# Modulation rows of two feed-forwards one by one at four places of a group, and S1's low part taken by VectorE from its PSUM copy

### What is the reference?

```
mod = (silu_c @ w_mod[l] + b_mod[l])[:, None, :]        # 6 x 1024 per layer
mod = (c_act @ w_ada[l] + b_ada[l]).reshape(b, N_SUB, 3, D_MODEL)

def swiglu(h, w_in, w_out):                             # 1024 -> 2 x 2816 -> 1024
    g, u = jnp.split(h @ w_in, 2, axis=-1)
    return (jax.nn.silu(g) * u) @ w_out

x = x + gt_f * rmsnorm(swiglu(h, w_ffn_in[l], w_ffn_out[l]), g_post_ffn[l])
```

### Which lines change?

The 40 rows of l1_ffn and of s_ffn1 are no longer taken in pairs at two places of each group. They go one by one, straight into their column of `modv_l`, at up to four places: group 0 has 0, 2, 0, 1 rows at places 0 to 3, group 1 has 0, 0, 0, 1, and groups 2 to 9 have 1, 2, 1 and g % 2. `mod_acc`, its copies and their semaphore go. The loads of the rows follow their use, up to three ahead (there are three slots, as before). In all three feed-forwards the low part of S1 moves from GpSimd to VectorE, which reads ScalarE's copy of S1 in PSUM bank 7 before S2 overwrites it; the order of the high parts on ScalarE has S1 ahead of S2. `seven_u` of hidden tile 0 moves ahead of S2 of tile 1. In group 0 the first of the four input sums moves ahead, with two rows; in group 1 the work on the first S2 and S4 moves into the output adds.

```diff
-    mod_acc = const("mod_acc", [8])
...
-    def mod_group(dve, c, count, dst, where, i, n, number):
-
-        p = TAIL + c - MOD_TAIL
-        first = c - tail_chunk(c) + MOD_TAIL
-        dve.wait_ge(mod_copied, number)
-        for j in range(count):
-            mod_block(dve, p + j, [mod_acc[:, j:j + 1]], where, i, n)
-        dve.wait_ge(mod_ops, mod_ops_before(p + count) + i * n)
-        nc.vector.tensor_copy(dst[:, bass.ds(c - first + i * n, count)], mod_acc[:, 0:count]).then_inc(mod_copied, 1)
+    ROW_COUNT = MOD_LAST - MOD_TAIL
+
+    def rows_of(g):
+        return (0, 2, 0, 1) if g == 0 else (0, 0, 0, 1) if g == 1 else (1, 2, 1, g % 2)
+
+    def rows_until(g, place):
+        return sum(sum(rows_of(x)) for x in range(g)) + sum(rows_of(g)[:place + 1])
+
+    def tail_rows(dve, f, g, place):
+
+        if not f["mods"]:
+            return
+        end = rows_until(g, place)
+        for r in range(end - rows_of(g)[place], end):
+            c = f["mods"] + r
+            col = tail_chunk(c) - MOD_TAIL
+            mod_block(dve, TAIL + c - MOD_TAIL, [modv_a[0][:, col:col + 1]], dump[:])
+
+    def load_rows(sp, f, loaded_to, used_to):
+
+        if not f["mods"]:
+            return loaded_to
+        end = min(used_to + TAIL_SLOTS, ROW_COUNT)
+        for r in range(loaded_to, end):
+            load_mod(sp, TAIL + f["mods"] + r - MOD_TAIL)
+        return max(loaded_to, end)
...
-    POOL_LOWS = [A11, S3, S1, A12, PARTS + A11, A22, S4, PARTS + S3, PARTS + S1, PARTS + A12, OUT_Q, OUT_Q + 1, PARTS + A22,
+    POOL_LOWS = [A11, S3, A12, PARTS + A11, A22, S4, PARTS + S3, PARTS + A12, OUT_Q, OUT_Q + 1, PARTS + A22,
                  PARTS + S4, OUT_Q + 2]
-    DVE_LOWS = [S2, PARTS + S2]
+    DVE_LOWS = [S1, S2, PARTS + S1, PARTS + S2]
     PE_ORDER = [A11, S2, S3, S1, A12, PARTS + A11, PARTS + S2, A22, S4, PARTS + S3, PARTS + S1, PARTS + A12, PARTS + A22, PARTS + S4]
     SLOT_ORDER = PE_ORDER[:12] + [OUT_Q, OUT_Q + 1] + PE_ORDER[12:] + [OUT_Q + 2, OUT_Q + 3]
-    HI_ORDER = [A11, S2, S3, S1, A12, PARTS + A11, A22, S4, PARTS + S2, PARTS + S3, PARTS + S1, PARTS + A12, OUT_Q, OUT_Q + 1,
+    HI_ORDER = [A11, S1, S2, S3, A12, PARTS + A11, A22, S4, PARTS + S1, PARTS + S2, PARTS + S3, PARTS + A12, OUT_Q, OUT_Q + 1,
                 PARTS + A22, PARTS + S4, OUT_Q + 2, OUT_Q + 3]
     FIRST_SEVEN, LAST_SEVEN = 2, NG - 2
...
-        nc.vector.tensor_tensor(lo, item_raw(c, k), hi.bitcast(F32), ALU.subtract).then_inc(q_low_dve, 1)
+        nc.vector.tensor_tensor(lo, down_bank(), hi.bitcast(F32), ALU.subtract).then_inc(q_low_dve, 1)
...
         if k in DVE_LOWS:
-            eng.wait_ge(q_low_dve, before_items(f, g, 2) + DVE_LOWS.index(k) + 1)
...
-        dve.wait_ge(in_full, m // 2 + 2)
-        nc.vector.tensor_tensor(out(0), quarter(0, 1), quarter(0, 0), ALU.subtract).then_inc(in_sums, 1)
+        if part == 0:
+            dve.wait_ge(in_full, m // 2 + 2)
+            nc.vector.tensor_tensor(out(0), quarter(0, 1), quarter(0, 0), ALU.subtract).then_inc(in_sums, 1)
+            return
...
-        for k in (PARTS + S2, PARTS + S3, PARTS + S1, PARTS + A12, OUT_Q, OUT_Q + 1):
...
+            for k in (S1, S2, S3):
...
     def seven_s2(dve, f, c, g, b):
         dve.wait_ge(act_copied, s1_copies(f, g, b))
         raw_there(dve, c + 2 * b)
+        item_low_dve(dve, f, c, g, PARTS * b + S1)
+        dve.wait_ge(q_low_dve, before_items(f, g, 4) + 2 * b + 1)
         y = down_bank()
...
+        tail_rows(dve, f, g, 0)
+        seven_u(dve, f, g, 0)
         seven_s2(dve, f, c, g, 1)
-        seven_u(dve, f, g, 0)
         item_low_dve(dve, f, c, g, PARTS + S2)
         seven_s4(dve, f, c, g, 1)
         seven_c22(dve, f, g, 0)
-        mods(0)
+        tail_rows(dve, f, g, 1)
         seven_u(dve, f, g, 1)
         seven_third(dve, f, g, 0)
         seven_hidden(dve, f, g, 0)
         ffn_hidden_lo(dve, f, 2 * g + 1, 0)
         seven_c22(dve, f, g, 1)
-        mods(1)
+        tail_rows(dve, f, g, 2)
         dve.wait_ge(out_free, f["free0"] + CREDIT + 8 * g)
         for n in range(3):
             add(n)
@@ -1487,8 +1507,10 @@
         seven_third(dve, f, g, 1)
         add(4)
         seven_hidden(dve, f, g, 1)
-        for n in range(5, KC):
-            add(n)
+        add(5)
+        tail_rows(dve, f, g, 3)
+        add(6)
+        add(7)
         ffn_hidden_lo(dve, f, 2 * g + 2, 0)
...
-            pool.wait_ge(q_low_pool, len(POOL_LOWS) * ((i - 2) // 2) + POOL_LOWS.index(PARTS * b + S1) + 1)
+            hi_there(pool, f, c, g - 1 if g > FIRST_SEVEN else LAST_SEVEN - SEVEN, PARTS * b + S1)
...
-            for k in (A11, S3, S1, A12, PARTS + A11):
+            for k in (A11, S3, A12, PARTS + A11):
                 item_low_pool(pool, f, c, g, k)
...
-            if f["mods"]:
-                m0, each, dst = f["mods"]
-                i, count = 0, each[part]
-                mod_group(dve, m0 + sum(each) * g + part * each[0], count, dst, dump[:], 0, 0,
-                          MOD_GROUPS * (f["index"] - 1) + 2 * g + part)
             if beside:
...
-            if f["index"] > 0 and g == FIRST_SEVEN - 1:
-                mods(g, 0, group)
...
+            first_direct, last_direct = (f["index"] > 0 and g == x for x in (0, FIRST_SEVEN - 1))
+            if first_direct:
+                in_sums_dve(dve, f, 0)
+                tail_rows(dve, f, g, 1)
             if last_direct:
                 in_sums_low(dve, f)
-                seven_s2(dve, f, c + 6, g + 1, 0)
-            else:
-                mods(g, 0, group)
-            if f["index"] > 0 and g == 0:
-                mods(g, 1, group)
+            mods(g, 0, group)
...
                 if last_direct and n == 2:
+                    seven_s2(dve, f, c + 6, g + 1, 0)
+                if last_direct and n == 4:
                     item_low_dve(dve, f, c + 6, g + 1, S2)
                     seven_s4(dve, f, c + 6, g + 1, 0)
+                if last_direct and n == 6:
+                    tail_rows(dve, f, g, 3)
...
-            if f["index"] > 0 and g == 0:
-                in_sums_dve(dve, f)
-                return
+            if first_direct:
+                in_sums_dve(dve, f, 1)
+                tail_rows(dve, f, g, 3)
...
-    l1_ffn = ffn("l1_ffn", (n_hi, n_lo), y1, mods=(MOD_TAIL, (2, 2), modv_a[0]))
-    s_ffn1 = ffn("s_ffn1", (n_hi, n_lo), y1, mods=(MOD_LAST, (2, 2), modv_a[0]))
+    l1_ffn = ffn("l1_ffn", (n_hi, n_lo), y1, mods=MOD_TAIL)
+    s_ffn1 = ffn("s_ffn1", (n_hi, n_lo), y1, mods=MOD_LAST)
...
+            rows_in = [0]
+
             def step(c, d, group):
                 g, _, i = group
                 if f["index"] > 0:
+                    used = {0: rows_until(g - 1, 3) if g else 0, 1: rows_until(g, 0), 2: rows_until(g, 1), 5: rows_until(g, 2)}
                     for j in range(6):
                         load_behind(sp, f, c + RING + j)
-                        if j in (1, 3):
-                            mods(g, j // 2, i)
+                        if j in used:
+                            rows_in[0] = load_rows(sp, f, rows_in[0], used[j])
...
-            dve.wait_ge(mod_copied, MOD_GROUPS)
```

More of the change, by code:

```diff
@@ L289, in write_program @@
     c_landed, cact_ready = sem("c_landed"), sem("cact_ready")
-    mod_copied = sem("mod_copied")
     n_pair = sem("n_pair")
@@ L1178, in item_low_dve @@
         hi, lo = slot_views(f, turn_of(g, k))
-        nc.vector.tensor_tensor(lo, item_raw(c, k), hi.bitcast(F32), ALU.subtract).then_inc(q_low_dve, 1)
+        nc.vector.tensor_tensor(lo, down_bank(), hi.bitcast(F32), ALU.subtract).then_inc(q_low_dve, 1)
     def low_there(eng, f, c, g, k):
         if k in DVE_LOWS:
-            eng.wait_ge(q_low_dve, before_items(f, g, 2) + DVE_LOWS.index(k) + 1)
+            eng.wait_ge(q_low_dve, before_items(f, g, 4) + DVE_LOWS.index(k) + 1)
         elif k in POOL_LOWS:
@@ L1230, in full_pool, with in_sums_dve @@
         nc.gpsimd.tensor_tensor(full_in[:, ks, :], n_hi[:, ks, :].bitcast(F32), n_lo[:, ks, :].bitcast(F32), ALU.add).then_inc(in_full, 1)
-    def in_sums_dve(dve, f):
+    def in_sums_dve(dve, f, part):
         m = 8 * (f["index"] - 1)
@@ L1381, in seven_act @@
         seven_first_copy(act, f, g, 0)
-        for k in (PARTS + S2, PARTS + S3, PARTS + S1, PARTS + A12, OUT_Q, OUT_Q + 1):
+        for k in (PARTS + S1, PARTS + S2, PARTS + S3, PARTS + A12, OUT_Q, OUT_Q + 1):
             item_hi(act, f, c, g, k)
@@ L1394, in seven_act @@
             down_copy(act, f, g + 1, 0)
-            for k in (S2, S3, S1):
+            for k in (S1, S2, S3):
                 ahead(k)
@@ L1422, in seven_s4 @@
         i = chunks_done(f, g, b)
-        dve.wait_ge(q_low_dve, before_items(f, g, 2) + b + 1)
+        dve.wait_ge(q_low_dve, before_items(f, g, 4) + 2 * b + 2)
         if i >= 1:
@@ L1452, in seven_hidden, with seven_dve @@
         nc.vector.tensor_tensor(c_bank(b), c_bank(b), f["silu"][:, m % 2, :], ALU.mult).then_inc(sem(f["tag"] + "_hid"), 1)
-    def seven_dve(dve, f, c, g, mods):
```

(23 more changed lines are left out.)

### Where does the old version spend its time?

The page is one execution under the profiler, slowest core; times in us unless marked ns, Lnnn a source line. Parts: engine busy times, 40 slices in busy tenths (PEclk is TensorE's granted clock), DMA queues, the critical chain, the costliest instruction groups (busy, mean ns, idle before and its releaser), DMA issues. The chain is left out here.

```text
span 2860.5 us, 45036 instructions
## 1 busy us (share of the span) xinstructions
PE 2717.4 (95%) x17456; PEld 2420.6 (85%) x17456; DVE 1810.1 (63%) x2959; ACT 1234.8 (43%) x2261; POOL 1570.1 (55%) x994
## 2 busy tenths in 40 slices
PE   8989999999999999998998998999999999999998
PEld 6778888788999899877888877888877788889998
DVE  6788766676776688477777577766544532354554
ACT  3267432232554367334444433343454753334442
POOL 1333545454666433467887368887433344368784
PEclk8999999999999999999999999999999999999999
DMA  5323554443775322333444134444222223123321
GB/s 233 107 45 115 210 195 174 151 154 111 238 242 176 126 60 46 111 118 112 166 165 155 67 118 151 146 151 159 93 77 96 88 89 101 61 81 108 107 96 67
DMA packets 103920, 362.43 MB, mean 127 GB/s; under 512 B 12449, under 2 KB 14625, under 8 KB 102305
## 3 DMA queue, kind: packets, MB, share of 16 engines
q1 hardware_dynamic: 103714, 359.63, 36.9%
HBM read 338.61 MB, written 2.10 MB: 119 GB/s over the span
## 5 line engine op out<-in xcount | busy, mean ns | idle before, releaser
L334 POOL TENSOR_TENSOR w_lo<-raw,w_hi 128x1024 fp32r<-128x1024 f32 x277 | 704.4, 2549 | 717.6 <-ACT w_hi L328 655.8
L328 ACT ACTIVATE w_hi<-raw 128x1024 fp32r<-128x1024 f32 x285 | 297.9, 1055 | 516.2 <-PE ps L357 478.1
L1169 POOL TENSOR_TENSOR w_lo<-raw,w_hi 128x512 fp32r<-128x512 f32 x234 | 338.9, 1465 | 126.0 <-ACT w_hi L1153 125.5
L357 PE MATMUL ps<-h_hi,w_hi 128*128 128x512 f32 (+1 forms) x1096 | 362.9, 346 | 9.2 <-DVE h_lo L633 4.4
L357 PE MATMUL ps<-ffn_hi,w_hi 128*128 128x512 f32 (+1 forms) x868 | 318.2, 367 | 55.2 <-DVE y L1464 33.5
L357 PE MATMUL ps<-h_lo,w_hi 128*128 128x512 f32 (+1 forms) x1096 | 356.4, 340 | 0.0
L357 PE MATMUL ps<-h_hi,w_lo 128*128 128x512 f32 (+1 forms) x1096 | 356.1, 340 | 0.0
L357 PE MATMUL ps<-n_hi,w_hi 128*128 128x512 f32 (+1 forms) x976 | 340.7, 349 | 10.4 <-DVE n_lo L891 9.5
L357 PE MATMUL ps<-n_hi,w_lo 128*128 128x512 f32 (+1 forms) x976 | 329.3, 337 | 0.0
L357 PE MATMUL ps<-n_lo,w_hi 128*128 128x512 f32 (+1 forms) x976 | 329.2, 337 | 0.0
L357 PE MATMUL ps<-ffn_lo,w_hi 128*128 128x512 f32 (+1 forms) x868 | 314.8, 363 | 0.0
(11 more groups left out here) (397 smaller groups left out, 7022.4 us busy)
## 6 DMA issues: line engine op xcount, KB each, us to landing
raw<-w_stream SPq DMA_DIRECT2D x441, 512.0 KB, 3.3
modraw<-mod_stream SPq DMA_DIRECT2D x102, 512.0 KB, 4.7
mod_extra<-mod_stream SPq DMA_DIRECT2D x74, 512.0 KB, 4.8
mod_pair<-mod_first SPq DMA_DIRECT2D x7, 1024.0 KB, 12.5
l_qs<-l_q_hi SPq DMA_DIRECT2D x32, 128.0 KB, 2.3
l_qs<-l_q_lo SPq DMA_DIRECT2D x32, 128.0 KB, 2.3
l_qs<-l_q_hi SPq DMA_DIRECT2D x16, 192.0 KB, 2.9
l_qs<-l_q_lo SPq DMA_DIRECT2D x16, 192.0 KB, 3.5
```

The source lines that it names most:

```text
L328: nc.scalar.activation(w_hi[:, c % RING, :], raw[:, c % RING, :], ACT.Copy).then_inc(hi_ready, 1)
L334: nc.gpsimd.tensor_tensor(w_lo[:, c % RING, :], raw[:, c % RING, :], w_hi[:, c % RING, :].bitcast(F32), ALU.subtract).then_inc(lo_ready, 1)
L357: mm = nc.tensor.matmul(out, w[a], x[b][:, off:off + n], start=first and i == 0, stop=last and i == 2)
L1169: ins = nc.gpsimd.tensor_tensor(lo, item_raw(c, k), hi.bitcast(F32), ALU.subtract)
```

### How long did it take before?

| | |
|---|---|
| time, median of 3 runs | 2858.51 us (2853.72 to 2858.6) |
| the profiled execution | 2862.7 us, its span 2860.5 us |
| TensorE matmul busy | 2717.4 us (95%) |
| VectorE busy | 1810.1 us (63%) |
| GpSimd busy | 1570.1 us (55%) |
| ScalarE busy | 1234.8 us (43%) |
| granted TensorE clock, mean | 0.981 of full speed |
| 1300 to 1620 us (l1_ffn) | PE busy 290.95 us, DVE 221.51 us, clock 0.99 |
| 1720 to 2000 us (s_ffn1) | PE busy 253.55 us, DVE 194.71 us, clock 0.96 |
| 2540 to 2800 us (s_ffn2) | PE busy 258.97 us, DVE 137.54 us, clock 1.00 |

### Faster or slower?

New time over old: 0.9767, so faster.

The changed kernel takes 2790.63 us (median of 4 runs, 2790.12 to 2792.66) against 2858.56 us before (4 runs, 2853.72 to 2859.78): a ratio of 0.9767, 95% interval 0.975 to 0.9784, 67.9 us less. The profiled execution has a span of 2788.3 us against 2860.5, 72.2 us less; the profiled one of before was among its longer runs. In the 20 further runs of the kernel before that stand beside the experiments it took 2846.4 to 2864.1 us, with a mean granted clock of 0.989 to 0.981; the four of the changed kernel lie within 2.6 us of each other, all at 0.987.

A forecast was written before the change was run, and what follows sets the result against it. TensorE was taken to bound the three feed-forwards, stopping for VectorE in l1_ffn and s_ffn1. Gains of 43.7 + 15 = 59 us less 8 us given back made 51 us less: 2807 us, range 2793 to 2828.

The forecast's parts named there:

- the price of TensorE's stops: In l1_ffn and s_ffn1, the 16 stops at output banks were counted at their own length, 43.7 us in all.
- 8 us given back: Rows kept, S1 subtractions added on VectorE, a row ahead of `seven_u`, S1 low ahead of S2: 0.5 us per group lost.
- TensorE stops once in each of 16 groups: In l1_ffn and s_ffn1's seven-product groups, TensorE stops for an output bank VectorE has not emptied, 43.7 us in all.
- The first add comes 2.6 us earlier or more: At VectorE's output adds, one row, no copy and early loads bring the first add some 2.6 us forward, the mean stall.
- the 4.6 us: VectorE's time from coming to the first row until the output adds; about 1.4 to 2 us were to stay.
- About 15 us more go in the first groups: Early groups lose rows ahead of the multiply; most of the adds' 7.8 + 6.9 us and `pair_u`'s 6.9 us should go.
- GpSimd's lighter load gains nothing: Taking work off GpSimd brings no time, since TensorE does not wait for it there.
- s_ffn2 stays the same: s_ffn2, which has no rows, should keep its time, VectorE being idle in most of a group.

### Why was the prediction wrong?

The prediction named the right place and the right way, but its sum, 51 us, was short of the measured 67.9 us, and its range ended at 2793 us, above the measured 2790.6. The step that failed is the price of TensorE's stops: it took the 16 of them at their own length, 43.7 us, and they were worth about 62. A second term, 8 us given back, was 0. Point by point:

- "TensorE stops once in each of 16 groups because VectorE, behind two rows and a copy, empties the output banks late; that goes, 43.7 us." Right as to the cause, and this is the main cause of the gain. After the change no such wait is left, and groups 3 to 9 of l1_ffn and s_ffn1 run at the 31.08 us of s_ffn2 (34.0 and more before). With the rows' part of the change alone, S1 left on GpSimd, the kernel took 2795.9 us against 2859.1.
- "The first add comes 2.6 us earlier or more, by the wait for data, the second row and the copy." Right, and each of the three has a share. Without the copy alone a group takes 32.9 us instead of 34.0 (2830.9 us in all), with the rows loaded early alone 32.8 (2841.3 us), and the changed kernel with again two rows ahead of the adds 31.6 to 31.9 (2803.3 us). One reading was off: the 4.6 us run from the start of the first row, and the wait of 1.65 us stands ahead of it, so VectorE spent 6.3 us at this place. The forecast said "or more" and did not suffer from it.
- "S1's low part and a row ahead of `seven_u` give back 0.5 us per group, 8 us." This term was mis-sized: it is 0. TensorE is busy for 217.6 of 217.6 us in groups 3 to 9, with the low part of S1 on VectorE as on GpSimd.
- What a stop costs. The prediction priced each stop at its own length. Here is the largest miss. In s_ffn1 before, TensorE's granted clock was 0.97 in seven groups, against 1.00 in l1_ffn with stops of nearly the same length, and they lasted 8.4 us longer; after the change both stretches have 1.00 and the same 217.6 us. In groups 2 to 9 of the two feed-forwards before, the clock fell to half, 1.2 of 2.4 GHz, for 27.2 us in seven stretches, of which TensorE was busy for 25.87. These are three of them: the stretch, its length, then busy us of PE, PEld (TensorE's weight loads), DVE, ACT and POOL, the granted clock as a share of 2.4 GHz, the DMA share and GB/s:

```profile
1311.20:1314.60 3.40, 3.40 (x18) 3.40 (x17) 1.45 (x3) 1.36 (x4) 3.40 (x4) 0.50 0.81 278
...
1884.60:1891.40 6.80, 6.14 (x23) 5.57 (x24) 4.38 (x8) 2.94 (x6) 3.17 (x3) 0.50 0.00 0
1922.20:1925.60 3.40, 3.40 (x11) 2.85 (x11) 2.29 (x5) 1.80 (x5) 0.61 (x1) 0.50 0.00 0
```

  Each of the seven begins within 5 us of the start of a stop. At half the clock half of that busy time is lost, about 13 us; after the change these groups have a clock of 1.00. Groups 2 to 9 lost 64.6 us in all: 43.7 are the stops behind the adds, 2.6 the shorter waits for `pair_u`, about 13 the lower clock, and the remaining 5 or so go with the restart after a stop (at a clock of 1.00 a group shrank by 2.9 to 3.0 us for a stop of 2.65). That stops bring the clock down was shown by making them: with extra work on VectorE in s_ffn2, whose clock was 1.00, TensorE stopped for 33.5 us in 8 groups, the clock there fell to 0.93 and the groups grew by 50.9 us. The Trainium skill (TensorE: Matmul & The Clock Gate, "HAM oscillation — how this bites in real kernels") describes a kernel whose TensorE falls from the higher to the lower of these two levels again and again through its own gaps. The trace agrees in that, with 27.2 us at 0.50 behind stops. Not each stop does it: l1_ffn before kept 1.00 through seven of them. Which do was not settled.
- "About 15 us more go in the first groups, with the adds' 7.8 + 6.9 us and `pair_u`'s 6.9 us." Half right, 7 us. The sums of the whole span held 3.2 us that stand in other feed-forwards (2.2 of the adds, 1.0 of `pair_u`). Group 0's stop went and `pair_u`'s waits shrank by 2.6 us, but groups 0 and 1 together became only 4.5 us shorter, because TensorE now waits 8.2 us for the adds of group 1 of l1_ffn and s_ffn1, where it waited 5.6. The trace shows a reason that the prediction left out, the early loads of the rows. They stand in one queue with the loads of the weights. In l1_ffn after the change the queue stood still for a slot that VectorE had not yet freed, up to 18.7 us at a time, then loaded the row and only then the weight blocks behind it; ScalarE sat idle for 10.27 us until such a block was there (11.81 us in s_ffn1; before, the same instruction waited 3.90 us, for TensorE), and VectorE 5.8 and 4.2 us for ScalarE's high parts. From the timelines of the queue (SPq) and of ScalarE after:

```profile
1269.79 0.33 SPq L403 DMA_DIRECT2D mod_extra<-mod_stream  x1
...
1274.57 1.06 ACT L326 ACTIVATE w_hi<-raw 128x1024 fp32r<-128x1024 f32 x1 [10.27 <-DMA raw<-w_stream]
```

  With the rows loaded early and nothing else changed, groups 0 and 1 grew by 4.2 us in l1_ffn, which fits. No run moved this load behind the weights.
- "GpSimd's lighter load gains nothing, s_ffn2 stays the same." Right as far as the runs show: s_ffn2's groups take 31.08 us before and after, with the low part of S1 on either engine. Whether the move adds a few us in the changed kernel stays open: 2790.1 to 2792.7 us with it and 2790.9 to 2799.3 without. Put on VectorE alone, with the pairs kept, it made the kernel slower, 2884.5 us against 2859.1, for the most part by the clock, 0.92 and 0.95 in the two stretches.

So the errors were one loss that didn't come (8 us), one gain that was half of its size (about 8 us less), and what the stops cost beyond their length, which was left out (some 13 us by the clock and 5 by the restart). With 3 us elsewhere that leads from 51 to the 72.2 us between the profiled executions. The 67.9 us of the medians are less, since the profiled run of the kernel before was among its longer ones.

### What carries over to other kernels?

When an engine off the critical path frees buffers for the one on it, look at what stands right ahead of the freeing instruction, and move work from there to where the engine waits anyway; total busy time needs no change (170.2 to 172.4 us here, for 20.8 us of gain). Before pricing a stop of TensorE, read the granted clock of its stage: a stop of about 2.65 us was worth 3.0 us per group where the clock was 1.00, and 4.2 us where it was 0.97. A wait for data may hide a slower instruction behind it: taking 2.3 us of waits away brought 1.2 us. A load that waits for its slot holds up all loads behind it in its queue, so see what stands there before moving it ahead (ScalarE sat idle for 10.27 us here).

### What did the runs show of the hardware?

- Stops of TensorE of 4.2 us on average, once in a group of 37 us, brought its granted clock from 1.00 to 0.93 over seven groups, and cost 1.5 times their length (50.9 us for 33.5 us of stops in 8 groups).
- A copy of two columns, 128x2, took 1.10 us, nearly as much as a whole row of 128x1024 (1.33 us), and was as large a share of the delay as the waits for data. Over the kernel before, the 40 such copies took from 0.17 to 2.24 us. Which it was hung on GpSimd: 35 of them took 1.10 us or more, and each ended within 0.04 us of the end of a GpSimd instruction that ran beside it; the other five, at 0.17 us, had no GpSimd instruction beside them. The timeline of VectorE before at two copies, and of GpSimd beside them:

```profile
1331.30 0.17 DVE L471 COPY modv_l<-mod_acc 128x2 f32<-128x2 f32 x1
...
1501.85 1.10 DVE L471 COPY modv_l<-mod_acc 128x2 f32<-128x2 f32 x1
```

```profile
1327.94 2.24 POOL L1169 TENSOR_TENSOR spare_lo<-raw,spare_hi 128x512 fp32r<-128x512 f32 x1
...
1500.69 2.24 POOL L1169 TENSOR_TENSOR w_lo<-raw,w_hi 128x512 fp32r<-128x512 f32 x1
```

  The first copy finds GpSimd idle since 1330.18; the second one ends at 1502.95, with GpSimd's subtraction (1502.93).
- The same row instruction, 128x1024 from two SBUF operands, took from 1.18 to 3.45 us over the whole kernel before, 168 times in all. The 23 with no GpSimd instruction beside them took 1.18 to 1.23 us each, the 145 others 2.06 us in the median. The same instruction with one operand in PSUM (`ps`) took 1.21 to 1.22 us all 16 times, 10 of them beside a GpSimd instruction, and VectorE's S1 and S2 subtractions of 128x512, also with one operand in PSUM, 0.67 to 0.70 us throughout. Groups of instructions before: times, busy us and mean ns of one, then the idle time ahead:

```profile
L417 DVE CUSTOM_DVE_ANT_0 dump<-mod_extra,modraw 128x1024 f32<-128x1024 f32 x79 | 156.4, 1980 | 16.3 <-DMA mod_extra<-mod_stream 12.2
L417 DVE CUSTOM_DVE_ANT_0 dump<-mod_extra,ps 128x1024 f32<-128x1024 f32 x10 | 12.2, 1216 | 0.8
```

  The Trainium skill (SBUF — State Buffer, "SBUF: two separate sides") says that VectorE and GpSimd share a pair of SBUF ports, which the one that starts first holds for its whole instruction, a VectorE operation with two SBUF inputs among those that need it. The rows agree with it. It would also explain why early loads brought half of what was expected: a row that no longer waits for its data then waits for GpSimd. No run took GpSimd's work away, so that part is argued and not shown.
